# Pool work placed among the attention heads of the mixer, and keys before values for the other half

## What was changed

In the mixer, the pool projections come between heads (`u`), their sums in three parts (`pool`) and their maps (`pw`) as single steps of the same order; `('u', 2, *)` and `('u', 3, *)` stand among the pieces of the last head. Numerator and denominator of a tile share one bank and one addition; the third group's tiles hold four keys blocks instead of eight; probabilities have four buffers instead of two; the merge is in four steps. The output projection waits for each of its eight inputs by itself. In the other half's stage all keys are made before all values, and the memory input is fetched after the eleventh key is written out.

```diff
 def oth_order():
-    for kind in 'vk':
+    for kind in 'kv':
...
                 if kind == 'k':
                     late.append((age, ('swap', hd, hf)))
-                    many = 1 + (n % 3 == 0)
+                    many = n >= 9
                 else:
-                    many = n >= 6
-                    for _ in range(2 if n >= 3 else 0):
+                    many = 2
+                    for _ in range(2 if n >= 2 else 0):
                         if mems:
                             yield mems.pop(0)
...
+ATT = [(j, g, t) for j in range(4) for g in range(3) for t in range(8 if g < 2 else 4)]
+NPT = 4
 def mixer_order():
...
+    pieces = []
     for j in range(4):
         for g in range(3):
+            if (j, g) == (3, 2):
+                pieces += [(kind, j, g, hf) for kind in 'qk' for hf in range(2)]
+                pieces += [('u', 2, 0), ('u', 2, 1), ('v', j, g, 0), ('v', j, g, 1), ('u', 3, 0), ('u', 3, 1)]
+            else:
+                pieces += [(kind, j, g, hf) for kind in 'qkv' for hf in range(2)]
+        if j in (1, 2):
+            pieces += [('u', j - 1, 0), ('u', j - 1, 1)]
+    ready, scored, vt, held, extra, pw = [], [], [], [], [], []
+    made = {}
+    slot = 0
+    while pieces or ready or scored or vt or extra or pw:
+        slot += 1
+        swap, new = None, []
+        if pieces:
+            st = pieces.pop(0)
+            yield st
+            if st[0] in 'qk':
+                swap = ('swap',) + st
+            elif st[0] == 'v':
+                if st[3] == (0 if st[1:3] == (3, 2) else 1):
+                    new = [a for a in ATT if a[:2] == st[1:3]]
+                if st[3] == 1:
+                    held.append(st[1:3])
+            elif st[2] == 1:
+                extra += [('pool', st[1], n) for n in range(3)]
+                pw.append(st[1])
+        for key in vt:
+            yield ('vt',) + key
+            made[key] = slot
+        vt, held = held, []
+        ripe = [a for a in scored if made.get(a[:2], slot) < slot]
+        for a in ripe[:2]:
+            yield ('value',) + a
+            scored.remove(a)
+            if a[1:] == (2, 3):
+                extra = [('merge', a[0], n) for n in range(4)] + extra
+        many = 2 if len(ready) > 5 or not pieces or (slot % 3 == 0 and len(ready) > 2) else 1
+        for a in ready[:min(many, NPT - len(scored))]:
+            yield ('score',) + a
+            scored.append(a)
+            ready = ready[1:]
+        if swap:
+            yield swap
+        for _ in range(1 if pieces else 2):
+            if extra:
+                yield extra.pop(0)
...
+WO_ORDER = [(oc, hf) for hf in range(2) for oc in range(4)] + [(oc, hf) for oc in range(4, KC) for hf in range(2)]
+WO_PARTS = (0, 1, 4, 5, 6, 2, 3, 7)
...
-        rings = {'A': [0, 1, 6], 'B': [2, 3], 'C': [4, 5], ...}
+        rings = {'A': [0, 1, 2], 'S': [3, 4], 'N': [5, 6], 'G': [0, 1, 2, 5, 6, 7], ...}
...
-        for g in range(4):
-            wt = weights()
-            for hf in range(2):
-                project(('u', g, hf), 'A', wt, KC, lambda k: XN[:, k, hs(hf)])
-            used()
-            for hf in range(2):
-                pe.wait_ge(pw_in, pw_in.at('pw'))
-                pe.wait_ge(dve_done, dve_done.at(('pl', g)))
-                ps = next_bank(('pw', g, hf), 'B')
-                nc.tensor.matmul(ps[:], PW[:, g, :], PL[:, hs(hf)], start=True, stop=True).then_inc(
-                    pe_done.h, pe_done.up(('pw', g, hf)))
...
+            ps = next_bank(('wo', oc, hf), 'X')
+            for n, k in enumerate(WO_PARTS):
+                if k < 4:
+                    pe.wait_ge(act_done, act_done.at(('ccp', k, 1)))
+                else:
+                    pe.wait_ge(dve_done, dve_done.at(('cca', k - 4, hf)))
+                ins = nc.tensor.matmul(ps[:], wo[oc][:, k, :], joined(k, hf), start=n == 0, stop=n == 7)
...
         for st in mixer_order():
             if st[0] in 'qkv' and st[3] == 0:
                 load(win2[(st[1] * 3 + st[2]) * 3 + 'qkv'.index(st[0])], KC)
-        pool.wait_ge(pe_done, pe_done.at(('end', 'att')))
-        pool.wait_ge(act_done, act_done.at(('end', 'att')))
-        pool.wait_ge(dve_done, dve_done.at(('end', 'att')))
-        nc.gpsimd.dma_start(out=PW[:], in_=poolw.rearrange("g c d -> c g d")).then_inc(pw_in.h, pw_in.up('pw', 16))
-        for g in range(4):
-            load(win2[36 + g], KC)
+                if st == ('v', 0, 2, 0):
+                    ...
+                    nc.gpsimd.dma_start(out=PW[:], in_=poolw.rearrange("g c d -> c g d")).then_inc(
+                        pw_in.h, pw_in.up('pw', 16))
+            elif st[0] == 'u' and st[2] == 0:
+                load(win2[36 + st[1]], KC)
```

More of the change, by code:

```diff
@@ L127, in oth_order @@
     yield ('memstat',)
[L130 to L140, removed]
+ATT = [(j, g, t) for j in range(4) for g in range(3) for t in range(8 if g < 2 else 4)]
+NPT = 4
 def mixer_order():
-    held = []
+    pieces = []
     for j in range(4):
@@ new lines, in mixer_order @@
+    made = {}
[36 more added lines that the diff above has]
+                yield extra.pop(0)
+        if pw and not any(e[:2] == ('pool', pw[0]) for e in extra) and made.get(('pool', pw[0]), slot) < slot:
+            yield ('pw', pw.pop(0))
+        for g in pw:
+            if not any(e[:2] == ('pool', g) for e in extra):
+                made.setdefault(('pool', g), slot)
+        ready += new
@@ L253, in program @@
     UPH = sb("UPH", [128, 4, 8], F32)
-    SQG = [sb("sqg%d" % i, [128, 512], F32) for i in range(3)]
-    RSS = [sb("RS%d" % i, [128, NT], F32) for i in range(2)]
+    SQG = [sb("sqg%d" % i, [128, 512], F32) for i in range(2)]
+    RSS = [None, sb("RS1", [128, NT], F32)]
+    free_at = top[0]
+    SQG.append(sb("sqg2", [128, 512], F32))
+    RSS[0] = sb("RS0", [128, NT], F32)
     ACC = sb("ACC", [128, NT], F32)
+    cos2_at = top[0]
     COS2 = sb("COS2", [128, NT], F32)
@@ L304, in program @@
     QG = sb("qg", [128, 3, NT], BF16)
-    KG = sb("kg", [128, 3, 2 * NT], BF16)
-    VG = sb("vg", [128, 3, 16, 128], BF16)
+    KG = [sb("kg%d" % g, [128, NT + OTH_WIDTH[g]], BF16) for g in range(3)]
+    VG = [sb("vg%d" % g, [128, (9, 12, 16)[g], 128], BF16) for g in range(3)]
     VTS = sb("vts2", [128, NT], BF16)
[L308 to L314, removed]
+    ND = sb("nd", [128, 2, NT], F32)
+    PT = [sb("pt%d" % i, [128, 384], BF16) for i in range(NPT)]
+    PW = sb("pw", [128, 4, 128], BF16)
+    PL = sb("pl", [128, NT], BF16)
+    B4 = sb("b4", [128, NT + 16], F32)
+    top[0] = free_at
     UP = sb("up", [128, NT + 16], F32)
     A1 = sb("a1", [128, NT + 16], F32)
-    B4 = sb("b4", [128, NT + 16], F32)
-    PW = sb("pw", [128, 4, 128], BF16)
-    PL = sb("pl", [128, NT], BF16)
+    PEX = [sb("pe%d" % i, [128, 384], BF16) for i in range(2)]
+    assert top[0] <= cos2_at
+    top[0] = cos2_at
+    CCP23 = sb("ccp23", [128, 2, NT], BF16)
     top[0] = shared
@@ L380, in score_tile @@
             kts = [kt for kt in (t - 1, t, t + 1) if kt >= 0]
-            keys = [KG[:, g, kt * 128:(kt + 1) * 128] for kt in kts]
-            vals = [VG[:, g, kt, :] for kt in kts]
+            keys = [KG[g][:, kt * 128:(kt + 1) * 128] for kt in kts]
+            vals = [VG[g][:, kt, :] for kt in kts]
             return keys, vals, 0 if t else 128, 128
@@ L386, in score_tile, with merged, pooled, joined @@
             lts = [0, 1, 2] if lb else [0, 1]
-            keys = [KG[:, g, 512 * lt + r:512 * lt + 512:4] for lt in lts]
-            vals = [VG[:, g, (r * 2 + lt) if lt < 2 else 8 + r, :] for lt in lts]
+            keys = [KG[g][:, 512 * lt + r:512 * lt + 512:4] for lt in lts]
+            vals = [VG[g][:, (r * 2 + lt) if lt < 2 else 8 + r, :] for lt in lts]
             return keys, vals, 0 if lb else 128, 128
-        keys = [KG[:, g, (t * 8 + r8):2 * NT:16] for r8 in range(8)]
-        vals = [VG[:, g, t * 8 + r8, :] for r8 in range(8)]
+        keys = [KG[g][:, (t * 4 + r4):2 * NT:16] for r4 in range(4)]
+        vals = [VG[g][:, t * 4 + r4, :] for r4 in range(4)]
         return keys, vals, 384, 64
[L394 to L398, removed]
+    att_index = {a: i for i, a in enumerate(ATT)}
+    last_tile = (7, 7, 3)
+    def merged(buf3d, g, t):
+        if g == 2:
+            return buf3d.rearrange("p a (l s) -> p a l s", s=16)[:, :, :, t * 4:t * 4 + 4]
+        if g == 1:
+            r, lb = t // 2, t % 2
+            return buf3d[:, :, 512 * lb + r:512 * lb + 512:4]
+        return buf3d[:, :, t * 128:(t + 1) * 128]
+    def pooled(g, hf):
+        return (CCP01 if g < 2 else CCP23)[:, g % 2, hs(hf)]
+    def joined(k, hf):
+        return pooled(k, hf) if k < 4 else CCA[:, k - 4, hs(hf)]
     staged = {}
@@ L421, in tensor_program @@
         tenant = {}
-        turn = {'A': 0, 'B': 0, 'C': 0, 'F': 0, 'O': 0, 'X': 0, 'T': 0}
-        rings = {'A': [0, 1, 6], 'B': [2, 3], 'C': [4, 5], 'F': list(range(8)), 'O': list(range(7)), 'X': list(range(6)), 'T': [6, 7]}
```

(146 more changed lines are left out.)

138 lines of the change are left out of this document (28 added, 110 removed).

## What the kernel has to compute

```python
def hybrid_mixer(u, positions, w_in, pool_w, pool_scale, w_out):
    z = u @ w_in                       # 2048 -> [pool 512 | q 1536 | k 1536 | v 1536]
    u_pool = z[..., :POOL_WIDTH]
    q, k, v = ...                      # 12 heads of 128 = 3 dilation groups x 4 heads
    q = rope(q, positions)
    k = rope(k, positions)
    for g, (window, dil) in enumerate(((128, 1), (512, 4), (2048, 16))):
        o, l = dilated_window_attention(q[:, :, sl], k[:, :, sl], v[:, :, sl], window, dil)
    # head j of the three groups merged by softmax-denominator weights -> 512
    attn = jnp.sum(softmax(lses)[..., None] * outs, axis=0)
    # 4 channel groups: centred mean over 2/4/8/16 positions minus token, 128x128 map, scale
    pool = multiscale_pool(u_pool, pool_w, pool_scale)
    return jnp.concatenate([pool, attn], axis=-1) @ w_out

h = h + 0.5 * swiglu(rmsnorm(h))            # FFN 1
h = h + hybrid_mixer(rmsnorm(h))
h = h + memory_cross_attention(rmsnorm(h), rmsnorm(mem))
h = h + 0.5 * swiglu(rmsnorm(h))            # FFN 2
out = rmsnorm(h)
```

## Baseline

| | us |
|---|---|
| Time, median of 3 runs | 3866.09 (3762.92 to 4258.66) |
| The profiled execution's own time | 3762.92 |
| Its span on the slowest core | 3761.9 |
| PE (TensorE) busy | 3520.6 (94%) |
| DVE (VectorE) busy | 1477.7 (39%) |
| ACT (ScalarE) busy | 591.2 (16%) |

### One profiled run, no edit

How to read it: one execution, slowest core, us unless ns; L and a number is a source line. 1 busy time by engine, 2 the same in 40 slices (tenths; PEclk the granted TensorE clock), 3 DMA queues, 4 the chain that set the end, 5 groups by cost and what they waited for, 6 DMA issues and landing times.

```text
span 3761.9 us, 44841 instructions; the slowest of 8 cores (3751.6 to 3761.9 us)
## 1 busy us (share of the span) xinstructions
PE 3520.6 (94%) x16918; PEld 1668.7 (44%) x17256; DVE 1477.7 (39%) x2309; ACT 591.2 (16%) x1031; POOL 339.4 (9%) x643
## 2 busy tenths in 40 slices
PE   7999999999889999999999878774999999999996
PEld 3444444444445445454454344442444444444442
DVE  4535323225572222222223654454553323233236
ACT  3000000001341001011011222220551000000011
POOL 0001000110011011001110000000001000110001
PEclk9999999999999999999999999997999999999998
DMA  6545354555868558567576432212325344553457
GB/s 156 86 78 96 52 83 69 86 93 114 177 112 143 94 101 147 83 107 126 84 123 110 77 60 52 46 29 38 90 60 98 50 83 70 83 97 53 80 83 169
DMA packets 140066, 342.14 MB, mean 91 GB/s; under 512 B 32464, under 2 KB 44880, under 8 KB 139600
## 3 DMA queue, kind: packets, MB, share of 16 engines
q0 software_dynamic: 91376, 291.41, 47.1%
q1 hardware_dynamic: 48480, 47.84, 4.3%
HBM read 606.19 MB, written 20.19 MB: 167 GB/s over the span
## 4 chain that ended last, share of the span: by engine, by line
PE 91%; DVE 5%; issue 2%; DMA 1%; ACT 1%; SPq 0%; DVEq 0%; POOL 0%; ACTq 0%
PE ps L523 56%; PE ps L563 24%; PE ps L467 5%; PE ps L699 1%; PE ps L500 1%; PE ps L509 1%; DVE den L1288 1%; PE ps L574 1%; DMA HB<-xT_oth 1%; DVE HB L1392 1%; PE ps L646 1%; DVE RS L974 0%; DVE vts L1237 0%; PE ps L659 0%; PE ps L665 0%
## 5 line engine op out<-in xcount | busy, mean ns | idle before, releaser
L523 PE MATMUL ps<-XN,wfm 128*128 128x512 bf16 (+1 forms) x9862 | 2196.8, 381 | 42.0 <-DVE XN L980 16.4
L523 PEld LDWEIGHTS ps<-XN,wfm 128*128 128x128 bf16 x10096 | 987.0, 99 | 1207.5 <-issue 79.0
L563 PE MATMUL ps<-actb,wd 128*128 128x512 bf16 x4140 | 909.2, 379 | 4.5
L563 PEld LDWEIGHTS ps<-actb,wd 128*128 128x128 bf16 x4224 | 413.2, 98 | 498.5
L795 ACT ACTIVATE sg<-sg 128x512 f32<-128x512 f32 x264 | 166.3, 630 | 2220.8 <-DVE sg L1023 2220.8
L1051 DVE SCALAR_TENSOR_TENSOR HB<-ps,HB 128x512 f32<-128x512 f32 x384 | 265.6, 692 | 537.2 <-PE ps L563 521.6
L1031 DVE TENSOR_TENSOR sg<-sg,ps 128x512 f32<-128x512 f32 x264 | 181.6, 688 | 611.3 <-PE ps L523 583.8
L1023 DVE TENSOR_TENSOR sg<-ps,RS 128x512 f32<-128x512 f32 x264 | 182.4, 691 | 599.9 <-PE ps L523 593.5
L1035 DVE TENSOR_TENSOR actb<-sg,RS 128x512 bf16<-128x512 f32 x264 | 182.7, 692 | 28.6 <-DVE sg L1031 1.4
L1411 POOL DMA_DIRECT2D wfm<-w1gu x176 | 93.5, 534 | 1001.8 <-PE ps L523 911.1
L742 ACT ACTIVATE sqg<-HB 128x512 f32<-128x512 f32 x210 | 131.5, 629 | 209.2 <-DVE HB L1051 157.0
(11 more groups left out here) (157 smaller groups left out, 1450.9 us busy)
## 6 DMA issues: line engine op xcount, KB each, us to landing
wfm<-w1gu POOLq DMA_DIRECT2D x176, 512.0 KB, 6.9
wd<-w1d POOLq DMA_DIRECT2D x128, 352.0 KB, 4.8
wfm<-w2gu POOLq DMA_DIRECT2D x88, 512.0 KB, 5.7
wfm<-win POOLq DMA_DIRECT2D x68, 512.0 KB, 7.6
wd<-w2d POOLq DMA_DIRECT2D x80, 352.0 KB, 5.7
HB<-xT_oth SPq DMA_DIRECT2D x16, 512.0 KB, 15.5
HB<-xT_own SPq DMA_DIRECT2D x32, 256.0 KB, 5.7
wfm<-wck POOLq DMA_DIRECT2D x16, 512.0 KB, 9.5
```

What stands on the lines that cost most here:

```text
L523: ins = nc.tensor.matmul(ps[:, 0:w], wt[:, k, :], XN[:, k, hf * 512:hf * 512 + w], start=k == 0, stop=k == KC - 1)
L563: ins = nc.tensor.matmul(ps[:], wd[:, j, :], ACTB[j][:, hs(hf)], start=j == 0, stop=j == G - 1)
```

## Timing with the edit

The edit saved 3.5% of the run time.

| | before | after |
|---|---|---|
| Median of all runs (14 each), us | 3786.28 (3762.92 to 4477.25) | 3650.18 (3639.96 to 4351.05) |
| Ratio, 95% interval | | 0.9647 (0.9622 to 0.9671) |
| Profiled execution's own time / span, us | 3762.92 / 3761.9 | 3640.10 / 3639.1 |
| PE busy in it | 94% | 97% |
| Granted clock, mean of the slowest core | 0.975 | 0.983 |

The change makes the kernel 3.5% faster, within 3.3% and 3.8%. The profile after is of core 5, the one before is of core 0.

The account below looks back on a forecast made before the run. TensorE was taken to bound the kernel almost everywhere except the mixer, where it idles waiting for the vector engine. The terms, 58 + 45 + 8 - 15 + 4 = 100 us off 3763, gave 3663 us, range 3610 to 3715.

Parts of the forecast that it names:

- The pool's waits: Mixer's pool stretch, 2544.9 to 2633.9 us: hiding TensorE's waits for weights and sums behind heads saves 58 us.
- a new end behind the last piece: After the last projection piece: last head's values, its merge and fourth group's sums on the vector engine cost 15 us.
- The heads: Mixer's four rounds of three heads: 45 us less idle time and 8 us less from lost clock.
- half of 90 us of idle time: Four rounds of heads: buffers, one addition, merge in parts and pool filler take away half TensorE's idle time, 45 us.
- 8 us of lost clock: Rounds of heads, at a clock of 0.94: some lost clock goes with the idle time, 8 us.
- the four probability buffers: Rounds of heads: two more probability buffers, among the remedies that together take away 45 us of idle time.
- The pool as filler: Rounds of heads: pool pieces as filler, among the remedies that together take away 45 us of idle time.
- The other half's stage: Stage with 13 us idle of 100 at a clock of 0.91: the new order may give 4 us.
- The strongest rival: Rounds of heads: pool's 30 us of sums delay rotations and masks, clock falls, 3785 us; chance of slower 0.04.

## Afterwards

### Why the prediction came close, and which of its terms were off

The kernel became 3.5% faster because TensorE waits far less for other engines in the mixer, and most of that came from the attention heads, not from the pool. Up to the output projection the mixer took 518.5 us and takes 382.9 us. The runs that undo one part at a time give the shares in the time of the whole kernel:

| part | us | how measured |
|---|---|---|
| weights of the pool asked for early | -18 | taken alone in the kernel before, 3757 to 3761 against 3773 to 3778 us |
| banks in turn, joint addition, buffers, merge in parts | about -45 | rest of the sum; with one bank alone put back into the changed kernel 3690 to 3695 against 3640 us |
| order inside the heads | -52 | put back besides the pool's place, 3657 to 3661 against 3709 to 3712 us |
| pool steps among the heads | -17 to -21 | pool moved behind all heads, 3657 to 3661 against 3640 us |
| other half's stage, order and fetch together | +7 | put back alone, 3633 against 3640 us |

The second line is derived. The ratio goes from 0.9952 with the early weights alone to 0.9855 with the old order of heads and the pool last, 37 us of 3765, and in that the other half's 7 us of loss are included. In the traces the heads of that second kernel are 51 us shorter than before. The parts of the line were not tried one by one. The kernel before lay anywhere from 3763 to 3788 us, so none of the lines is known to better than some 10 us, save where two changed kernels are compared; those repeat within a few us.

**The pool's waits.** The prediction took 58 us off for the pool stretch and put 15 us back for a new end behind the last piece: 43 us. The early weights gave 18 us and the pool's place 17 to 21, together 35 to 39 us. This was right in kind and near in size. The new end was foreseen: after the last value tile of the changed kernel TensorE waits 17.96 us for the sums of the fourth group, with the last merge in front of them in VectorE's queue, and 1.08 us for a copy.

**The heads.** The prediction said that half of 90 us of idle time would go, 45 us, and 8 us of lost clock with it. This is the term that was mis-sized: the twelve heads took 428.4 us in the kernel before and 327.3 us with the pool moved behind them, 101 us less. TensorE's idle time in them fell from 93.9 to 13.1 us, 81 us, and its busy time, for the same matmuls at a granted clock of 0.98 instead of 0.93, from 335.1 to 314.9 us, 20 us. The step that failed is "half", and the 8 us of clock with it.

Each wait had a remedy of its own in the change, and the rows of waits would have let one count them: 29.5 us for the one bank of the numerators and the one of the denominators, gone where a tile's two sums share a bank, two banks are taken in turn and one addition reads both (with the old order of heads kept, none of this wait was left); 18.0 us for masked probabilities and 30.6 us for copies of v, most of which the new order removes by putting whole projection pieces between a score and its value, and between the last v piece and its transposes (18.9 and 25.7 us with the old order put back, 3.1 and 3.7 us without); and 8.0 us at the mixer's start, absent where the first head's pieces have six banks (this one was not tried alone). These make 86 us, of which 7.5 us are left with the pool behind the heads.

The prediction also counted the four probability buffers as a remedy. With one bank for the sums they were none: with two buffers the time was 3684 to 3686 us, with four 3690 to 3695 us on another chip, and on cores 0 to 3, at the same granted clock of 0.980 to 0.981, 3674 to 3685 and 3674 to 3682 us. Two buffers with two banks were not tried.

The Trainium skill, in "Perfetto Trace Analysis", section "Optimization Strategy", says that consistent bubbles on the engine that should be saturated can mean there is no SBUF or PSUM for the next tile. The changed kernel with one bank for its sums instead of two agrees: 26 waits of up to 8.0 us, 41.7 us in all, stand ahead of its value tiles. The section "Optimizing Scalar/DVE Operations" of the same page of the Trainium skill advises breaking up instructions of an unsaturated vector engine that cause bubbles elsewhere. The reciprocal of the merge took 6.55 us in one piece, and the transposes of v behind it waited up to 8.3 us; in two pieces of 3.36 us the longest such wait of the changed kernel is 3.7 us. The split was not tried alone; with the split but the old order of heads 25.7 of 30.6 us stayed, and the longest wait was still 7.2 us.

**The pool as filler.** The prediction had pool pieces fill idle time between heads. In the new order there is none left to fill: with the pool behind all heads TensorE was idle for 2.4 to 2.9 us in 90, with pool pieces among them for 4.2 to 4.4 us in 89.

**The other half's stage.** The prediction gave it 4 us of gain, and it lost 7 us: a wrong sign. In the kernel its memory input takes the space of two key buffers, so with the keys first it can be fetched only when they are written out, at 1021 us on core 5; it lands from 8.8 to 15.9 us later, and the vector and scalar engines, whose queues have the memory's steps among those of the values, wait 11.0 and 10.7 us for it. TensorE then waits twice for over 6 us (6.67 and 6.36) for copies that ScalarE makes behind steps of the memory. Before, the input was fetched at the stage's start, at 958 us on core 0, and neither engine waited for it. That the fetch and not the order of keys and values costs the 7 us is read from these waits; the run that put back both does not part them. The prediction looked at TensorE's idle time alone and not at where the new fetch stood.

**The sum.** The terms gave 100 us, the profiled executions differ by 122.8 us. An error of 48 us in the heads (101 against 53) was partly offset by one of 11 us in the other half's stage and one of 4 to 8 us in the pool's net; that gives 129 to 133 us, and the 6 to 10 us left over are within the spread of the eight cores (3752 to 3762 us before, 3627 to 3639 us after). That a sum with one term off by 48 us missed by only 23 us is in part luck: the errors of the other terms had the opposite sign. The strongest rival, that the pool's sums in VectorE's queue would hold up rotations and masks, did not come: in the two rounds with pool sums VectorE's busy time rose from 50.8 of 105 us to 56 to 57 of 89, and TensorE's idle time fell from 22.7 to 4.2 to 4.4 us.

### What to carry to other kernels

List every wait of the bottleneck engine in the stretch by what releases it, and ask for each whether the change removes its cause; a flat share of the idle time is a poor estimate. Waits for a bank can go without more banks, where the results of a tile share one and the tiles alternate; waits for another engine's result go with independent work placed between producer and consumer. The two add up: about 50 us each here, the first together with the joint addition and the merge in parts. A fetch that is moved behind the release of a shared buffer must be checked for its landing, since engines that work in order carry its delay to work that does not need it.

### What the runs showed of the hardware

- A reciprocal is slow on VectorE: 6.55 us for 128x1024 f32 and 3.36 us for half of it, where the multiply that follows takes 1.23 and 0.70 us.
- The memory input, 2 MB in four transfers on SyncE's queue, took 8.8 to 15.9 us to land on core 5 of the changed kernel and 6.4 to 11.9 us on core 0, where the DMA engines were busy for 0.80 and 0.67 of the time from 1000 to 1100 us. Of the eight cores, core 0 began to use it first (at 1022.4 us) and had the shortest span (3626.7 us), core 5 began last (at 1029.9 us) and had the longest (3639.1 us). In the kernel before it took 7.1 to 21.4 us on core 0, and no engine waited for it.
- The granted clock was lower where TensorE had more gaps, though not in step with them: 0.94 in a round with 22.7 us idle in 105, 0.96 and 1.00 in two rounds with 4.4 and 4.2 us in 89, 0.88 in the last round with its gap of 18 us. Where gaps went, the time fell by more than they had lasted: over the twelve heads 81 us of idle time went, and the heads shrank by 101 us.
